# The weight remainder on GpSimd as one instruction instead of eight

## The diff under test

On GpSimd the remainder of a weight tile is formed by one instruction over all 8 chunks (128 x 2048 elements) in place of eight instructions of 128 x 256. The waits ahead of it and the one count of `w_lo` behind it stay as they were.

```diff
@@ split(st, k) of GpSimd @@
                 s = st.slot(k + 1)
                 pool.wait_ge(w_hi, st.tile(k + 1) + 1)
                 pool.wait_ge(w_lo, st.tile(k + 1))
-                for c in range(KC):
-                    ins = g.tensor_tensor(wl[s][:, c, :], raw[s][:, c, :], wh[s][:, c, :].bitcast(F), ALU.subtract)
-                ins.then_inc(w_lo, 1)
+                g.tensor_tensor(wl[s][:], raw[s][:], wh[s][:].bitcast(F), ALU.subtract).then_inc(w_lo, 1)
```

## The computation

```python
proj = n @ w_in                       # all projections: x @ w, float32
(qa, ka, va, iq, ik, iw, qb, kb, vb, g_low, og) = _split(proj, AB_SIZES)
...
score = einsum('bths,bth->bts', relu(einsum('bthd,bsd->bths', iqb, ik) * 64 ** -0.5), iwb * 8 ** -0.5)
_, idx = lax.top_k(score, topk)       # DSA: keys picked for each query
...
lg = log_sigmoid(g_low @ w_gate_up + b_gate) / 16.0
ob = gla_chunked(qb, kb, vb, lg)      # GLA: chunks of 64 tokens, a state carried from chunk to chunk
```

## Where the time went without the edit

| | before |
|---|---|
| time, median of 3 runs | 1708.98 us (1708.69 to 1711.17) |
| the profiled execution: time, span | 1708.69 us, 1706.5 us |
| TensorE matmul busy | 1644.5 us (96%) |
| VectorE busy | 885.6 us (52%) |
| ScalarE busy | 603.8 us (35%) |
| GpSimd busy | 277.7 us (16%) |
| GpSimd `wl` at line 1366 | 96 instructions, 72.6 us in all, from 453.4 us to 675.6 us of the span |

### Its profile

How to read it: one execution, slowest core, us unless ns; L and a number is a source line. 1 busy time by engine, 2 the same in 40 slices (tenths; PEclk the granted TensorE clock), 3 DMA queues, 4 the chain that set the end, 5 groups by cost and what they waited for, 6 DMA issues and landing times.

```text
span 1706.5 us, 20225 instructions
## 1 busy us (share of the span) xinstructions
PE 1644.5 (96%) x7650; PEld 1333.1 (78%) x7650; DVE 885.6 (52%) x1157; ACT 603.8 (35%) x799; POOL 277.7 (16%) x297
## 2 busy tenths in 40 slices
PE   6999999999998899899999999999997999999999
PEld 5887877777676677588888888888885888888887
DVE  6425454565668785554343434456675543434343
ACT  5323333225224345342221212457664421212121
POOL 3001111014324254221010102200000210101010
PEclk9999999999989999999999999999998999999999
DMA  5222222322210212022222222221120322232222
GB/s 178 99 99 74 98 74 75 122 75 98 74 50 33 82 50 74 26 99 99 99 99 99 98 98 99 99 75 51 73 75 4 120 93 104 79 101 93 98 99 99
DMA packets 24724, 146.56 MB, mean 86 GB/s; under 512 B 3648, under 2 KB 4944, under 8 KB 7760
## 3 DMA queue, kind: packets, MB, share of 16 engines
q1 hardware_dynamic: 24656, 145.62, 24.2%
HBM read 143.52 MB, written 2.10 MB: 85 GB/s over the span
## 4 chain that ended last, share of the span: by engine, by line
PE 87%; DVE 8%; ACT 2%; issue 2%; POOL 1%; DMA 0%; DVEq 0%; SPq 0%; ACTq 0%; POOLq 0%
PE ps_G L401 26%; PE ps_G L402 26%; PE ps_G L403 26%; PE ps_AV L500 1%; PE ps_ST L464 1%; PE ps_C L474 1%; PE ps_C L490 1%; DVE wide L1745 1%; DVE top L1741 1%; DVE cl L1487 1%; PE ps_SX L643 1%; PE ps_AV L588 1%; PE ps_C L561 1%; POOL wl L1366 0%; ACT Sb L975 0%
## 5 line engine op out<-in xcount | busy, mean ns | idle before, releaser
L401 PE MATMUL ps_G<-nh,wh 128*128 128x512 f32 x1056 | 415.0, 393 | 7.9 <-DVE nl L1897 5.5
L403 PE MATMUL ps_G<-nh,wl 128*128 128x512 f32 x1056 | 412.8, 391 | 0.0
L402 PE MATMUL ps_G<-nl,wh 128*128 128x512 f32 x1056 | 412.5, 391 | 0.0
L925 ACT ACTIVATE wh<-raw 128x2048 fp32r<-128x2048 f32 x131 | 250.0, 1909 | 326.3 <-PE ps_G L403 311.8
L401 PE MATMUL ps_G<-ch,wh 128*128 128x512 f32 x880 | 355.9, 404 | 6.2 <-POOL wl L1366 4.1
L402 PE MATMUL ps_G<-cl,wh 128*128 128x512 f32 x880 | 345.7, 393 | 0.0
L403 PE MATMUL ps_G<-ch,wl 128*128 128x512 f32 x880 | 345.3, 392 | 0.0
L1433 DVE TENSOR_TENSOR wl<-raw,wh 128x2048 fp32r<-128x2048 f32 x119 | 274.3, 2305 | 132.6 <-ACT wh L925 128.7
L401 PEld LDWEIGHTS ps_G<-nh,wh 128*128 128x128 f32 x1056 | 199.1, 189 | 55.0 <-issue 7.7
L403 PEld LDWEIGHTS ps_G<-nh,wl 128*128 128x128 f32 x1056 | 198.9, 188 | 41.6
L402 PEld LDWEIGHTS ps_G<-nl,wh 128*128 128x128 f32 x1056 | 199.1, 189 | 40.7 <-issue 0.2
(11 more groups left out here) (247 smaller groups left out, 1589.9 us busy)
## 6 DMA issues: line engine op xcount, KB each, us to landing
raw<-wst SPq DMA_DIRECT2D x132, 1024.0 KB, 4.8
h<-xT SPq DMA_DIRECT2D x8, 256.0 KB, 5.7
outT<-h SPq DMA_DIRECT2D x8, 256.0 KB, 2.0
tabs<-rb_d SPq DMA_DIRECT2D x1, 1024.0 KB, 11.0
tabs<-tab_d SPq DMA_DIRECT2D x1, 1024.0 KB, 5.3
tabs<-tab_d SPq DMA_DIRECT2D x1, 512.0 KB, 3.7
small<-small_d SPq DMA_DIRECT2D x1, 192.0 KB, 8.3
small<-swap_d SPq DMA_DIRECT2D x1, 128.0 KB, 3.6
```

The costliest lines, as they stand in the source:

```text
L401: mm(o, ah, bh, start=first, stop=False)
L402: mm(o, ah, bl, start=False, stop=False)
L403: return mm(o, al, bh, start=False, stop=last)
L925: A(wh[s][:], raw[s][:], ACT.Copy).then_inc(w_hi, 1)
```

## On the chip

New time over old: 1.0072, so slower.

The kernel became slower: 1722.98 us (1721.81 to 1724.24) against 1708.84 us for the kernel before in the same runs, a ratio of 1.0072 with an interval of 1.0056 to 1.0088, or 14.1 us. All nine executions of it on record lie between 1718.84 and 1724.24 us. The profiled execution has a span of 1719.4 us, 12.9 us more than before.

What follows compares the result with a forecast made beforehand. TensorE was taken to bound the kernel nearly everywhere; one GpSimd split on the path, in the second GLA step, would shorten by 1 us and the other eleven give nothing, making 1708.0 us, range 1705.0 to 1710.3.

Steps and rivals of the forecast that it cites:

- The cost of the new instruction: Each GpSimd split: one instruction of 2048 elements takes about 4.8 us undisturbed in place of 5.5, saving 0.7 us.
- The gain at TensorE: Second GLA step: TensorE waits about 1 us less for the GpSimd split, so the end comes 1 us sooner.
- the crowded split: The GpSimd split on the path in the second GLA step: its eight subtractions, 7.50 us, were to become 6.5.
- TensorE's wait: TensorE's idling for the split in the second GLA step, claimed to fall from 4.1 to about 3.1 us.
- The other splits: Eleven GpSimd splits said to end before TensorE or the next slot needs them; shortening them is worth nothing.
- the contention: VectorE operations beside a split waiting for one long GpSimd instruction: strongest way to end slower, 1717 us; slower had chance 0.08.
- two clashes: Two meetings of VectorE with a long GpSimd instruction on the path, each losing about 4 us if VectorE must wait.

## Review

### Why the prediction was wrong

The forecast was 1708.0 us, 1 us less than before, in a range of 1705.0 to 1710.3 us; the kernel took 1722.98 us instead of 1708.84.

**The main cause.** VectorE could not run an instruction with two operands in SBUF while GpSimd was reading SBUF: it stood until the GpSimd instruction ended. Eight short instructions let VectorE in between and cost it about 0.4 us per meeting (1.12 us instead of 0.69). One instruction of 4.6 us held it for 2.8 to 4.3 us per meeting, and five of these meetings lay on the chain that sets the end. Three measurements show it: with two instructions of half the length per tile the same VectorE instruction lost 2.05 us instead of 4.27 and the kernel took 1717.56 us; with only the last two splits of the second GLA step in one piece, two meetings came back and 7.2 us with them; with GpSimd filling the tile with zeros instead, which reads nothing, the instructions with two operands in SBUF took 0.69 us and the kernel 1703.87 us. The Trainium skill states it in "SBUF — State Buffer", section "Who interferes with whom": a Vector instruction with two SBUF inputs contends with a GpSimd instruction that reads SBUF and not with one that only writes, and whichever issues first keeps the pair of SBUF ports that the two engines share for its whole instruction. This case's traces agree: the four of the five that have two SBUF inputs ended 0.54 or 0.55 us behind the GpSimd instruction they had met, and beside a GpSimd instruction that only writes such an instruction kept its 0.69 us. The fifth has one SBUF input and ended 0.63 us behind; it is taken up in the last section.

**The cost of the new instruction was right.** The forecast was 4.8 us from the durations of 256 and 512 elements; the twelve splits took 4.52 to 4.76 us. The Trainium skill, "GPSIMD Engine Reference", section "Elementwise — side-by-side cycle accounting", gives 4497 ns for a tensor_tensor addition of this length in float32, and the trace agrees: the subtractions that met no VectorE instruction with two SBUF inputs took 4.52 to 4.58 us.

**The gain at TensorE was under-sized, and then lost.** The forecast let the crowded split shrink from 7.5 to 6.5 us and TensorE's wait from 4.1 to 3.1 us. The split shrank to 4.61 us, since VectorE stood aside for it, and the wait went to nothing. Part of that was luck: TensorE reached the tile 1.8 us later than before, as its granted clock was 0.56 from 542.3 to 546.0 us, where it was 1.00 in the same stretch before (542.0 to 545.7 us). With the last two splits of the second GLA step left in eight pieces each and the other ten in one, the clock there was as low (0.54) and the wait 2.6 us instead of 4.1. TensorE then came sooner to the state products of GLA, which VectorE had still to prepare, and waited 12.3 us for them instead of 1.3. What TensorE won at the one wait it paid back at the next.

**The other splits were taken as free.** The forecast judged the eleven others by who waits for their result, and found nobody. Their length matters by whom they hold up while they run: the ten that are not the last two of the second GLA step cost 3.5 us when they alone were in one piece, with VectorE held for 3.6, 3.5 and 2.8 us at three splits of the DSA steps.

**The failed step is the contention.** The prediction's sum puts it at nothing, without a reason, and leaves it to a rival, in which VectorE waits for one long GpSimd instruction: two clashes of 4 us, 1717 us, with slower as a whole at a chance of 0.08. That rival is the mechanism that the runs showed. Its price for two clashes was right: the first cost 4.27 us, and with only the last two splits of the second GLA step in one piece the kernel took 1716.78 us. The number was too low, as five counted. The trace of before held the sign that VectorE waits for whole instructions and does not merely slow down (start us, us, engine, line, operation; the two at line 1366 are single pieces of a split):

```profile
544.59 0.74 POOL L1366 TENSOR_TENSOR wl<-raw,wh 128x256 fp32r<-128x256 f32 x1
545.29 1.19 POOL L1366 TENSOR_TENSOR wl<-raw,wh 128x256 fp32r<-128x256 f32 x1
547.06 0.75 DVE L1760 SCALAR_TENSOR_TENSOR fb<-ps_C,par,tmp 128x512 f32<-128x512 f32 x1
```

VectorE's instruction of 1.12 us that starts at 544.75 us, beside the first of these pieces, ended at 545.87 us, 0.54 us behind that piece (545.33 us) and so at the same distance as behind a whole split. The next piece in turn took 1.19 us, where an undisturbed one costs 0.69, and ended 0.61 us behind VectorE's instruction: the two engines took turns. VectorE's instruction at 547.06 us, with one operand in PSUM, ran its undisturbed 0.75 us beside the same split. Slowing by a shared bandwidth would have to explain why one operand fewer frees it entirely; a wait until the GpSimd instruction under way ends fits all of this, and makes the cost of a meeting grow with the length of that instruction.

**What stays open.** TensorE ran at 0.43 us per matmul instead of 0.23 after its 12.3 us of idling, from 574 to 577 us, as it did for some 5 us after the 4.1 us before. VectorE's lag grew by 2.4 us there, but what this shift is worth at the end was not measured by itself. As an estimate it is small: the same 7650 matmuls kept TensorE busy 2.5 us longer in all (1647.0 against 1644.5 us), of a span 12.9 us longer. How much of each block is made up before the end was followed for VectorE alone.

### What to carry to other kernels

An instruction on GpSimd that reads SBUF is a stretch in which VectorE's instructions with two operands in SBUF wait, so its length is a price that others pay: keep it short where VectorE's chain is on the path, even if eight pieces cost GpSimd a microsecond more than one. Before merging instructions on one of the two engines, look in the timeline for instructions of the other that overlap them and take longer than their usual time, and price each such meeting at the whole rest of the merged instruction. Here GpSimd's work was off the critical path nearly everywhere, and the length of its pieces mattered more than their total: 17 us less work came with 14.1 us more time.

### What the runs showed of the hardware

- Also a VectorE instruction with a single SBUF input was held: the tensor_scalar of 128x1152 took 0.76 us while GpSimd only filled tiles with zeros, and 3.53 us beside the subtraction in one piece. At 0.76 us it handles 1.5 elements per ns and partition, against 0.9 (2048 elements in 2.29 us) for VectorE's own subtraction, and the casts, at 1.2 (512 elements in 0.43 us), were lengthened too (0.83 us beside the short pieces). The Trainium skill, "SBUF — State Buffer", section "Who interferes with whom", names tensor_scalar and cast as operations that can enter a mode with two ports and then contend; the trace agrees.
- Beside a fill with zeros, which writes only, a cast still took 0.69 instead of 0.43 us, while an instruction with two SBUF inputs kept its 0.69 us. A fill that met the tensor_scalar of 128x1152 took 2.34 us instead of 1.81.
- The kernel before was paying for this as well: with the subtractions replaced by fills with zeros, the time that VectorE's instructions lost between 440 and 720 us, against the shortest of their kind in the six traces, fell from 10.7 to 3.9 us. The kernel's time fell by 5.7 us, to which the shorter fills also contribute.
